# Moving conversion pieces from the start of a projection group to its end

**Profile.** How to read it: one execution, slowest core, us unless ns; L and a number is a source line. 1 busy time by engine, 2 the same in 40 slices (tenths; PEclk the granted TensorE clock), 3 DMA queues, 4 the chain that set the end, 5 groups by cost and what they waited for, 6 DMA issues and landing times. The chain is left out here.

```text
span 3766.8 us, 66113 instructions
## 1 busy us (share of the span) xinstructions
PE 3191.2 (85%) x18658; PEld 1938.3 (51%) x18659; DVE 2155.4 (57%) x5335; ACT 1538.5 (41%) x3032; POOL 823.0 (22%) x1002
## 2 busy tenths in 40 slices
PE   8997979788797976699999999998499999999920
PEld 3443434333343456577777777766355555555500
DVE  6574757566665764477677777766433333333358
ACT  6464656556555662233333333332122222222222
POOL 0000000000000001255445554553111111111145
PEclk9998989899898985799999999999799999999965
DMA  4456656574747534445554455433367778985378
GB/s 144 142 182 224 213 194 231 184 258 164 274 159 243 190 127 144 121 138 148 145 146 129 130 145 149 131 112 92 132 223 252 269 266 283 324 295 185 110 275 333
DMA packets 487498, 716.00 MB, mean 190 GB/s; under 512 B 92272, under 2 KB 241360, under 8 KB 486992
## 3 DMA queue, kind: packets, MB, share of 16 engines
q1 hardware_dynamic: 404096, 480.63, 41.3%
q10 hardware_dynamic: 54288, 146.56, 9.8%
q0 software_dynamic: 28864, 86.09, 6.3%
HBM read 442.22 MB, written 270.92 MB: 189 GB/s over the span
## 5 line engine op out<-in xcount | busy, mean ns | idle before, releaser
L338 PE MATMUL pP<-h_hi,w_hi 128*128 128x512 f16 (+1 forms) x1728 | 639.0, 374 | 86.1 <-ACT win L430 67.1
L338 PE MATMUL pP<-h_lo,w_hi 128*128 128x512 f16 (+1 forms) x1728 | 637.6, 373 | 0.0
L338 PE MATMUL pP<-h_hi,w_lo 128*128 128x512 f16 (+1 forms) x1728 | 635.9, 372 | 0.0
L1863 PE MATMUL ebank<-w_halves,rowsT_hi 128*128 x1568 | 485.4, 381 | 1.5 <-ACT rowsT_hi L1899 0.9
L529 DVE SCALAR_TENSOR_TENSOR halves<-stage,halves 128x512 f16<-128x512 f32 x384 | 254.6, 687 | 200.6 <-ACT halves L400 200.4
L400 ACT ACTIVATE halves<-stage 128x512 f16<-128x512 f32 x384 | 236.4, 625 | 273.7 <-DMA stage<-in_raw 264.4
L569 DVE SCALAR_TENSOR_TENSOR cv<-win,cols_sb,cv 128x512 f32<-128x512 f32 (+1 forms) x432 | 305.5, 707 | 35.8 <-issue 1.4
L338 PEld LDWEIGHTS pP<-h_hi,w_hi 128*128 128x128 f16 x1728 | 174.6, 101 | 293.1 <-ACT win L430 80.4
L1863 PE MATMUL ebank<-w_halves,rowsT_lo 128*128 x784 | 298.9, 381 | 0.0
L298 POOL TENSOR_TENSOR ss<-ss,eps 128x4 f32<-128x4 f32 (+1 forms) x9 | 2.2, 249 | 1295.7 <-ACT junk L386 1295.7
L338 PEld LDWEIGHTS pP<-h_hi,w_lo 128*128 128x128 f16 x1728 | 175.1, 101 | 191.7 <-issue 18.3
(11 more groups left out here) (344 smaller groups left out, 6666.9 us busy)
## 6 DMA issues: line engine op xcount, KB each, us to landing
stage<-in_raw SPq DMA_DIRECT2D x384, 256.0 KB, 4.0
split<-halves SPq DMA_DIRECT2D x384, 256.0 KB, 3.3
w_halves<-split SPq DMA_DIRECT2D x32, 2048.0 KB, 11.6
y<-yb ACTq DMA_DIRECT2D x98, 512.0 KB, 7.4
ft<-mixin SPq DMA_DIRECT2D x33, 1280.0 KB, 8.5
mixin<-qo ACTq DMA_DIRECT2D x128, 256.0 KB, 3.7
w_halves<-split SPq DMA_DIRECT2D x32, 1024.0 KB, 6.1
xt<-in_x SPq DMA_DIRECT2D x33, 512.0 KB, 5.2
```

Of the source, the lines that this page charges most:

```text
L338: ins = nc.tensor.matmul(pP[n % NPB][:, 0:N], w[:, k, c0:c0 + P], h[:, k, 0:N], start=(k + i == 0), stop=(k == KD - 1 and i == 2))
L1863: ins = nc.tensor.matmul((M0, M1)[p][:, :], x[p][:, k, :], w[:, bass.ds(s, 1), k, half, :].rearrange("p a n -> p (a n)"), start=(k + i == ...
```

**Timings so far.**

| what | value |
|---|---|
| measured, median of 3 | 3768.79 us (3768.46 to 3769.5) |
| profiled execution, its own time | 3768.46 us |
| its span in the profile | 3766.8 us |
| TensorE (PE) busy | 3191.2 us, 85% |
| VectorE (DVE) busy | 2155.4 us, 57% |
| ScalarE (ACT) busy | 1538.5 us, 41% |
| granted TensorE clock, mean | 0.925 of full |
| first and last projection matmul (line 338) start | 22.8 and 1419.3 us |
| one group in the middle (B step to B step) | 641.90 to 817.55 us |
| in the projection, ScalarE waits for a piece's load | 264.4 us, 206 times |

**Reference program.**

```python
h = rmsnorm(x, ln1_g)
proj = h @ w_in                      # (rows, 1024) @ (1024, 3080)
x_lru, y_lru = proj[..., :512], proj[..., 512:1024]
qkv, z = proj[..., 1024:2560], proj[..., 2560:3072]
xc, _ = causal_conv(x_lru, ...)      # 4 taps; then gates, recurrence h
out_a = hs * gelu(y_lru)
qkv_c = silu(causal_conv(qkv, ...))  # later: gated delta rule
o = rmsnorm(o) * silu(z)
x = x + concat([out_a, o]) @ w_out
x = x + hier_moe(rmsnorm(x, ln2_g), ..., w1, w3, w2)   # 32 experts, top 2
```

**Patch.** The order of the list in sequence() is rewritten, and nothing else. It has the same 106 steps with the same 56 pieces. The steps other than P keep their order among themselves. From the start of a group to just ahead of Q3 there are 8 P where there were 17; from Q3 to just ahead of Z0 both have 27; from Z0 to the end there are 21 P where there were 12, of which 6 stand behind Z3 where there was 1.

```diff
--- before.py
+++ after.py
@@ -107,15 +107,12 @@
 
     free = iter(range(PER_GROUP))
     p = lambda n=1: [("P", next(free)) for _ in range(n)]
-    out = [("Y", 0)] + p() + [("X", 0)] + p() + [("Y", 1)] + p() + [("X", 1), ("G", 0)] + p() + [("Y", 2)] + p(2)
-    out += [("X", 2), ("R", 0), ("G", 1)] + p() + [("Y", 3)] + p(2) + [("X", 3), ("O", 0), ("R", 1), ("G", 2)] + p()
-    out += [("Q", 0)] + p() + [("O", 1), ("R", 2), ("G", 3)] + p() + [("Q", 1)] + p() + [("S", 0), ("O", 2), ("R", 3)] + p()
-    out += [("Q", 2)] + p(2) + [("S", 1), ("O", 3)] + p()
+    out = [("Y", 0), ("X", 0)] + p() + [("Y", 1)] + p() + [("X", 1), ("G", 0), ("Y", 2)] + p() + [("X", 2), ("R", 0), ("G", 1)]
+    out += [("Y", 3)] + p() + [("X", 3), ("O", 0), ("R", 1), ("G", 2), ("Q", 0)] + p() + [("O", 1), ("R", 2), ("G", 3)]
+    out += [("Q", 1)] + p() + [("S", 0), ("O", 2), ("R", 3), ("Q", 2)] + p() + [("S", 1), ("O", 3)] + p()
     for m in range(3, QC):
         out += [("Q", m)] + p() + [("S", m - 1)] + [("N", 0)] * (m == 6) + [("B", 0)] * (m == 9) + p(2)
-    out += [("Z", 0)] + p() + [("S", QC - 1)] + p(3) + [("Z", 1)] + p(4) + [("Z", 2)] + p(3) + [("Z", 3)] + p()
-    assert next(free, None) is None
-    return out
+    return out + [("Z", 0), ("S", QC - 1)] + p(5) + [("Z", 1)] + p(5) + [("Z", 2)] + p(5) + [("Z", 3)] + p(6)
 
 
 def project_phase(nc, T, gb, cols):
```

**Forecast.** It took TensorE to bound the head and saturated DMA engines the tail. Tail cost of 13 to 15 us less 3 to 4 us returned nets 10 to 11 us a group, times 7 is 73 us: 3842 us, range 3802 to 3872.

**After the run.** New time over old: 1.0186, so slower.

The changed kernel takes 3838.15 us (median of 4 runs, 3837.86 to 3844.79) against 3768.62 us (median of 4) before: ratio 1.0186, 95% interval 1.0171 to 1.0203. That is 69.5 us or 1.9% slower, and clear of the noise.

What follows compares the result with a forecast made beforehand.

Steps and rivals of the forecast that it cites:

- TensorE bounds the head: Head, chunks Y0 to Q2: TensorE busy 61.3 of 61.5 us, DMA engines at 0.35, so nothing comes back there.
- the tail is bound by saturated DMA engines: Tail, Z0 to group end: DMA engines at 1.01 with 357 GB/s, TensorE busy only 9.3 of 24.4 us.
- The cost of the tail: Tail: nine more pieces before the next h_hi, with TensorE idle, cost 13 to 15 us per group.
- the observed pace of 1.7 us: Tail before the change: nine pieces beginning at 665.99 to 679.52 come about 1.7 us apart.
- What comes back: Gain per group: nothing in the head, at most 8.5 us in the Q stretch; 3 to 4 us taken.
- ScalarE's lag of some 3 us at Q3: At Q3: ScalarE drains it some 3 us after TensorE has it; counted toward the 3 to 4 us gain.
- the fuller stage buffers: Q stretch: the four stage buffers would be full a little longer; counted toward the 3 to 4 us gain.
- The sum: Projection, groups 1 to 7: net 10 to 11 us slower a group, times 7 is 73 us: 3842 us.
- The other side: Q stretch returns 8.5 us, nine tail pieces cost 6.2 us: 2.3 us faster a group, 3753 us; faster 0.06.

**Why the prediction was right.**

In this part a group has three stretches. The head runs from ScalarE's first h_hi to its drain of Q3, the Q stretch from there to the drain of Z0, and the tail from there to the next group's first h_hi. The change leaves 8 pieces of 17 in the head, 27 in the Q stretch as before, and 21 in the tail where there were 12.

**What bounds each stretch.** The prediction said that TensorE bounds the head, so that pieces there are nearly free, and that the tail is bound by saturated DMA engines. With eight pieces a group left out of the head the kernel became 17.9 us faster, and with eight left out of the tail 73.7 us faster, at the same amount of work. A group of groups 1 to 6 became 3.8 us shorter by the first and 12.5 us by the second. That is the main cause of the outcome: nine pieces a group were moved from a stretch where a piece costs some 0.5 us beside TensorE's chunks to one where it costs about 1.5 us. There the DMA share was 1.01 before the change already, TensorE had nothing left to do, and the next group's h_hi stands behind the last piece in ScalarE's order.

**The cost of the tail.** The prediction reckoned 13 to 15 us a group: nine pieces at 1.47 us by bytes at 357 GB/s, or at the observed pace of 1.7 us. Measured were 13.2 us, as the mean tail went from 24.2 to 37.4 us, or 1.47 us a piece. Meeting the byte rate so closely is in part luck. By group the tails grew by 11.8 to 15.4 us, and ScalarE's idle time between the last piece and h_hi, on which the prediction did not count, shrank by 0.9 us a group. Without that idle time the nine pieces cost 14.1 us, 1.57 us each. The pace of 1.7 us had chunks of Z among the pieces: the pieces behind the last Z drain of the changed kernel came 1.53 us apart. On bandwidth the Trainium skill, "DMA: Bandwidth & Descriptors", section "Bandwidth", gives about 358 GB/s as a core's share of HBM when both cores of a domain stream, and measured more for large loads of a core alone. This case has one core running, and its tails of small loads and stores ran at 357 GB/s before, 371 in one after, and 384 in the run with half the conversions, so the share is no hard ceiling here.

**That the bytes and not the engines set it.** With both engines converting only half of each piece, at the same bytes, the tail went from 37.4 to 36.1 us. With half the bytes and full conversion it went to 30.8 us and the DMA share from 1.03 to 0.77. The conversions are thus a small part, and the bytes a larger one, but half of them did not halve the tail. What stood close behind is the trip of a piece through the four buffers: a load is issued only when its buffer is free, and at half the bytes it still took 2.9 us to land for 4.1. One trip took 5.3 us there and 6.2 us in the changed kernel. So "saturated DMA engines bound the tail" holds at the full size and with little to spare.

**What comes back.** The prediction took 3 to 4 us a group, none of it in the head, and named ScalarE's lag of some 3 us at Q3. Measured were 3.4 us: 1.5 us in the head (80.3 to 78.8) and 1.9 us in the Q stretch (68.5 to 66.6). The part in the head is that lag, which by this cut ends the head. Up to Q3 TensorE keeps its pace in both kernels, and ScalarE drained Q3 2.8 us after its last matmul before and 1.4 us after it with the change. From the drain of Y0 to that of Q3 groups 1 to 6 took 65.7 us each before and 64.3 us each after. So the lag was halved, not removed, and the rest came from the Q stretch; whether by the fuller stage buffers that the prediction named, no run shows.

**The sum.** Forecast were 10 to 11 us a group, times 7, 73 us. Measured were 9.8 us in groups 1 to 6 and 7.7 in group 7: 67.7 us in the projection of the profiled executions, and 69.5 us between the medians. The time of 3838.15 us stands beside a forecast of 3842. Each group came out a little under the forecast, group 7 most.

**The other side.** The case for a faster kernel needed all 8.5 us of TensorE's idle time in the Q stretch to return, and a tail piece to cost VectorE's 0.69 us only. Neither held: 3.4 us returned in all, and a piece cost 1.47 us. Most of the idle time in the Q stretch is not the head's doing. The Q stretch shrank from 66.6 to 62.4 us with half the conversions and to 61.8 us with half the bytes, so it hangs on the 27 pieces that stand in the stretch itself.

**What to carry to other kernels.**

Background transfers belong where the DMA engines have room and where the engine that bounds the stretch does not wait for the ones that handle the transfers, not where the foreground work looks short. Read the DMA share by stretch, not over the span: in the kernel before it was 0.35 in the head and 1.01 in the tail, and a piece moved into the full one cost about its bytes over that stretch's rate. A list that orders several engines also sets who stands in front of the next round's first step, and work put there is paid almost in full.

**What the runs showed of the hardware.**

**The way back of a loop.** Groups 1 to 6 are the turns of one loop, and group 7 is written out behind it. At the end of a looped group ScalarE sits idle between its last piece and the first h_hi of the next turn, with TensorE's transpose long done: 3.1 to 4.4 us in the kernel before, 2.4 to 3.9 in the changed one, 2.0 to 5.2 over all runs. The rows end it by "issue", which is time in which the engine waited for nothing that the profile shows. One such turn of the changed kernel, and the same boundary from group 6 to group 7, which has none:

```profile
713.40 0.63 ACT L397 ACTIVATE halves<-stage 128x512 f16<-128x512 f32 x1 [0.64 <-DMA stage<-in_raw]
716.49 1.27 ACT L404 ACTIVATE h_hi<-pT,ln 128x512 f16<-128x512 f32 x2 [2.47 <-issue]
...
1261.69 0.63 ACT L397 ACTIVATE halves<-stage 128x512 f16<-128x512 f32 x1 [0.62 <-DMA stage<-in_raw]
1262.23 1.25 ACT L404 ACTIVATE h_hi<-pT,ln 128x512 f16<-128x512 f32 x2
```

The Trainium skill, "Advanced Engine Details and Errata", section "Control Flow Timing", gives 51 ns for a branch and about 108 ns for a compare and branch. The gap of 2 to 5 us is far more, so the branch alone does not explain it, and the measurement decides. The trace has a hint. In the 5 us from the last piece's end at 714.03 the DMA queue that the profile calls "instruction" moves five transfers of 8 KB:

```profile
q14 instruction: 5, 0.04, 2.8%
```

In the 5 us from 1261.07 it moves none. In all runs such transfers begin in the idle time of every looped turn, and none begins within 3 us of the first h_hi of group 7. That points to the fetching of instructions, which no run isolated. The idle time fell by about 1.1 us on average with the change (4.0 to 2.9 us over five turns, or 0.9 us for each of the six groups), which hides a part of the tail's growth.

**A longer idle of TensorE cost no more clock.** In the last 16.49 us of one changed tail it does nothing at a granted clock of 0.50, its lower level of 1.2 GHz, and in the kernel before it was at 0.58 over the last 15.29 us of one. The five boundaries behind groups 1 to 5 had TensorE wait 17.4 to 17.9 us each before and 28.5 to 33.5 us after the change. From the first h_hi to the drain of Y0 the groups behind them took 14.9 us on average before, at a clock of 0.66 to 0.78, and 14.4 us changed, at 0.67 to 0.82.
